# The Mamba-2 scan of a hybrid decoder step regrouped: sample state on GpSimd, mask in PSUM, gate and group norm inside the scan

## The chip, the core and the metric

The kernel runs on one core of a Trainium2 chip. The time is that of the device, in microseconds. Five engines have instruction streams of their own and meet only through semaphores: TensorE (PE in the profile; its weight loads PEld), Vector (DVE), ScalarE (ACT), GpSimd (POOL) and SyncE (SP), which here issues weight loads. Engines compute from SBUF (128 partitions) and from PSUM, eight banks of 128 x 512 floats, which TensorE writes.

## What is computed

One step of a two-layer decoder for a prompt of 256 tokens and 8 sample sequences of one new token each, with the same weights: Mamba-2 mixer, dense SwiGLU, a gated MLP mixer, a mixture of experts. The change lies in the mixer of layer 0. Of its reference:

```python
proj = h @ w_in                      # z, x/B/C, dt
xbc = silu(causal_dwconv(xpad, conv_w, conv_b, L))
dt = softplus(dt_raw + dt_bias);  a_neg = -exp(a_log)
# prompt, in chunks of 128 tokens:
la_cs = cumsum(dt * a_neg)
decay = exp(where(causal, la_cs[i] - la_cs[j], -inf))
y = (C_i . B_j * decay) @ (x * dt) + C @ h_prev * exp(la_cs)
# sample, one token on a carried state hs of 64 x 128 a head:
hs = exp(dt * a) * hs + (x * dt) B^T
y = C . hs
# both:
y = (y + d_skip * x) * silu(z)
y = y * rsqrt(mean(y * y over a group of 512) + eps) * gnorm_w
out = y @ w_out
```

There are 32 heads of 64 channels in 4 groups; B and C are shared by the 8 heads of a group. The new sample states are outputs too (8 x 32 x 64 x 128 floats, 8 MB in, 8 MB out).

## The kernel before

Channels lie on partitions, the 264 tokens (256 and 8) on the free axis. Every matmul in full precision is three: weights and activations are each split into a rounded first part and the rest. For a weight tile of 128 x 2048, ScalarE makes the first part (`split_1`, L377), Vector the second by a subtraction (`split_2`, L389); in the later stages GpSimd does a quarter of that subtraction (also L389). `dense_tile` multiplies one output tile (L938 to L940).

The mixer runs in these stages. The projection's x, B and C tiles with the convolution (24 tiles, Vector's L1405). Then the **scan**: 16 steps t, each two heads of the prompt and the same 128 channels of the 8 samples, and beside each step one z tile of the projection. Then the gate, the group norm and the output projection of 8 tiles m (`out_proj`), the residual (L1583) and the next norm.

One scan step on the engines: TensorE spreads the summed log decay of two heads over the partitions (`log_decay`, L1031) into a bank; Vector subtracts the column's own value and clamps at 0 (`segments`, L1508, four of 128x128); ScalarE takes the exponentials (L686, L690); Vector multiplies by C (L1519) and by the masked C.B product (L1522); TensorE makes y of step t-1, and Vector adds D x (`y_out`, L1495). For the samples: ScalarE multiplies each of the 8 states by its decay into one of 4 buffers (`hd`, L725), Vector adds B times x dt (L1537) into the state in SBUF, and then sums state times C for each of the 8 samples in an instruction with an accumulator (L1542). A nop signals `y_sample` (L1547). GpSimd's queue then stores the new state (L543) and loads the state of step t+2 into one of three slots `st` (L511). B and C of a group, which every partition needs, are spread by TensorE with a one-hot matmul (L1084) and copied by ScalarE (L709, `sbc`) at every fourth step. There GpSimd also scales x dt by the decay to the chunk's end (`weighted`, L520), for the prompt's state.

After the 16 steps ScalarE takes silu of all of z (L731), Vector multiplies (L1553), ScalarE squares, TensorE sums the squares over a group (L1095), and group by group: square root, reciprocal (L1343), scaling (L1561), the split into two parts (L745, L1567). The last rows of the convolution's input are transposed (L1104) and copied out (L1573) in between. The order on each engine is that of the code; there is no scheduler. The functions that the change touches:

## Time and profile before

| | us |
|---|---|
| median of three runs (1813.16 to 1816.39) | 1815.25 |
| profiled execution | 1813.57 |
| its span | 1811.5 |
| before the scan's head | 0 to 127.4 |
| head of the scan, up to the first sample step | 127.4 to 149.2 |
| from the first to the last sample step | 149.2 to 290.4 |
| gate, group norm, first two output tiles | 290.4 to 340.1 |
| rest of the output projection and next norm | 340.1 to 396.6 |
| dense SwiGLU, second layer, final norm | 396.6 to 1811.5 |

The stages are cut at events of the trace: the first and last `y_sample` signal, the square sum of the second output tile, the last part of the norm's result. Busy times of an engine are the union of its instructions' times; an instruction's own duration holds any time in which it was started and held up.

### The profile page before, as it was taken

Reading aid. Unit: us, or ns where it says so; the run is one execution under the profiler, and the core shown is the slowest. Engines: PE = TensorE matmul, PEld = TensorE weight load, DVE = VectorE, ACT = ScalarE, POOL = GpSimd, SP = SyncE. Lnnn points to the kernel's source line nnn. Section 1 sums busy time; section 2 is a strip of 40 time slices with the busy share of each in tenths; the row PEclk is TensorE's granted clock in tenths of the full one; section 3 lists DMA queues with packets and bytes.
Section 4 is the critical chain, followed back from the end, with each engine's and each line's share of the span. In section 5 each row is a group of like instructions: output and inputs, shape, how many; then the busy total and the mean of one; then the engine's idle time right before and its main releaser. Section 6 shows DMA issues by size and latency. Waiting matters only on the chain.

```text
span 1811.5 us, 26186 instructions
## 1 busy us (share of the span) xinstructions
PE 1676.7 (93%) x9438; PEld 1435.7 (79%) x9438; DVE 1350.5 (75%) x1733; ACT 1094.9 (60%) x1093; POOL 227.9 (13%) x140
## 2 busy tenths in 40 slices
PE   5898884879999899979999999999999999999995
PEld 4887773869999898958888888888888888888883
DVE  5797788544444676468979878889789888888985
ACT  5555555334443463347767777677777777777774
POOL 1002211025444222300000000000000000000000
PEclk9988787989999999979999999999999999999997
DMA  6345563356647544439999999999999999999995
GB/s 180 117 144 152 165 169 96 106 162 187 172 135 205 187 150 130 144 131 374 356 362 386 352 379 372 357 385 364 349 394 353 372 379 354 377 370 351 392 356 186
DMA packets 246213, 482.38 MB, mean 266 GB/s; under 512 B 10659, under 2 KB 151203, under 8 KB 245835
## 3 DMA queue, kind: packets, MB, share of 16 engines
q1 hardware_dynamic: 233152, 448.00, 70.0%
q0 software_dynamic: 7152, 26.03, 5.3%
q10 hardware_dynamic: 5838, 7.41, 1.2%
q8 instruction: 45, 0.74, 0.2%
q14 instruction: 26, 0.21, 0.0%
HBM read 463.80 MB, written 17.80 MB: 266 GB/s over the span
## 4 chain that ended last, share of the span: by engine, by line
PE 85%; DVE 8%; ACT 3%; DMA 2%; issue 1%; DVEq 0%; SPq 0%; ACTq 0%; POOLq 0%
PE bank L1296 12%; PE bank L1298 12%; PE bank L1297 12%; PE bank L938 8%; PE bank L939 8%; PE bank L940 8%; PE bank L1318 6%; PE bank L1317 6%; PE bank L1319 6%; PE bank L1270 1%; ACT part L377 1%; DVE part L389 1%; PE bank L1084 1%; DVE arena L1405 1%; DVE rs L1343 1%
## 5 line engine op out<-in xcount | busy, mean ns | idle before, releaser
L1896 DVE TENSOR_TENSOR raw_r<-raw_w,part 128x2048 fp32r<-128x2048 f32 x336 | 759.4, 2290 | 129.9 <-ACT part L851 119.0
L851 ACT ACTIVATE part<-raw_w 128x2048 fp32r<-128x2048 f32 x336 | 636.6, 1917 | 164.6 <-DMA raw_w<-in_moe_w_gu_dram 118.3
L1296 PE MATMUL bank<-part,xh 128*128 128x512 f32 x896 | 358.3, 400 | 1.5 <-DVE xl L1851 1.5
L1298 PE MATMUL bank<-part,xl 128*128 128x512 f32 x896 | 354.3, 395 | 0.0
L1297 PE MATMUL bank<-raw_r,xh 128*128 128x512 f32 x896 | 354.3, 395 | 0.0
L938 PE MATMUL bank<-ah,part 128*128 128x264 f32 x928 | 278.5, 300 | 11.4 <-DVE al L1356 8.0
L940 PE MATMUL bank<-al,part 128*128 128x264 f32 x928 | 269.2, 290 | 0.0
L1296 PEld LDWEIGHTS bank<-part,xh 128*128 128x128 f32 x896 | 168.4, 188 | 41.3 <-issue 1.9
L1298 PEld LDWEIGHTS bank<-part,xl 128*128 128x128 f32 x896 | 168.3, 188 | 41.2
L389 DVE TENSOR_TENSOR raw_r<-raw_w,part 128x1536 fp32r<-128x1536 f32 (+2 forms) x65 | 120.7, 1859 | 106.2 <-ACT part L377 105.7
L1297 PEld LDWEIGHTS bank<-raw_r,xh 128*128 128x128 f32 x896 | 168.6, 188 | 39.2
L938 PEld LDWEIGHTS bank<-ah,part 128*128 128x128 f32 x928 | 182.2, 196 | 19.7 <-issue 17.0
L389 POOL TENSOR_TENSOR raw_r<-raw_w,part 128x512 fp32r<-128x512 f32 (+1 forms) x62 | 148.1, 2393 | 300.5 <-ACT part L377 300.5
L940 PEld LDWEIGHTS bank<-al,part 128*128 128x128 f32 x928 | 181.1, 195 | 0.0
L1317 PE MATMUL bank<-part,hEh 128*128 128x512 f32 x448 | 180.3, 402 | 0.0
L377 ACT ACTIVATE part<-raw_w 128x2048 fp32r<-128x2048 f32 (+1 forms) x93 | 167.5, 1811 | 17.6 <-PE bank L940 11.6
L1318 PE MATMUL bank<-raw_r,hEh 128*128 128x512 f32 x448 | 177.0, 395 | 0.0
L1319 PE MATMUL bank<-part,hEl 128*128 128x512 f32 x448 | 176.8, 395 | 0.0
L939 PE MATMUL bank<-ah,raw_r 128*128 128x264 f32 x608 | 174.8, 287 | 0.0
L939 PEld LDWEIGHTS bank<-ah,raw_r 128*128 128x128 f32 x608 | 117.1, 193 | 0.0
L581 POOL DMA_INDIRECT sum_d<-moe,sidx x8 | 12.7, 1586 | 719.0 <-ACT moe L887 719.0
L1319 PEld LDWEIGHTS bank<-part,hEl 128*128 128x128 f32 x448 | 84.0, 187 | 20.5
(361 smaller groups left out, 2315.5 us busy)
## 6 DMA issues: line engine op xcount, KB each, us to landing
raw_w<-in_moe_w_gu_dram SPq DMA_DIRECT2D x227, 1024.0 KB, 5.6
raw_w<-in_moe_w_down_dram SPq DMA_DIRECT2D x112, 1024.0 KB, 5.0
raw_w<-in_ffn_w_gu_dram SPq DMA_DIRECT2D x44, 512.0 KB, 5.3
raw_w<-in_ssd_w_in_dram SPq DMA_DIRECT2D x20, 1024.0 KB, 5.2
raw_w<-in_sgu_w_in_dram SPq DMA_DIRECT2D x16, 1024.0 KB, 5.6
raw_w<-in_ffn_w_down_dram SPq DMA_DIRECT2D x16, 704.0 KB, 4.9
raw_w<-in_state_ssm_dram POOLq DMA_DIRECT2D x16, 512.0 KB, 5.9
out_dram<-raw_w POOLq DMA_DIRECT2D x16, 512.0 KB, 3.9
```

Source lines behind the costliest of these rows:

```text
L389: eng.tensor_tensor(second_half(n, a, b), raw_w[:, q, a:b], first_half(n, a, b).bitcast(F32), ALU.subtract).then_inc(S("part2_pool" if poo ...
L851: act.activation(first_half(ND + n, 0, SLOT), raw_w[:, q, :], ACT.Copy).then_inc(S("part1"), 1)
L938: mm(out, w[0], x[0], start=start, stop=False)
L939: mm(out, w[1], x[0], start=False, stop=False)
L940: return mm(out, w[0], x[1], start=False, stop=stop)
L1296: mm(out, xh[:, k, :], w[0][:, kk, c], start=(k == 0), stop=False)
L1297: mm(out, xh[:, k, :], w[1][:, kk, c], start=False, stop=False)
L1298: ins = mm(out, xl[:, k, :], w[0][:, kk, c], start=False, stop=(k == DT - 1))
L1317: mm(out, hEh[:, kf, :], w[0][:, kk, c], start=(kf == 0), stop=False)
L1318: mm(out, hEh[:, kf, :], w[1][:, kk, c], start=False, stop=False)
L1319: ins = mm(out, hEl[:, kf, :], w[0][:, kk, c], start=False, stop=(kf == ET - 1))
L1896: tt(second_half(ND + n, 0, SLOT), raw_w[:, q, :], first_half(ND + n, 0, SLOT).bitcast(F32), ALU.subtract).then_inc(S("part2"), 1)
```

## The change

Sample outputs come from the **old** state: since the new state is decay times old state plus x dt times B, its product with C is decay times (old state . C) plus x dt times (B . C). B . C is a scalar for each sample and group and is worked out once (during convolution tile 12), summed over partitions by one matmul, and put into x together with D. Vector's eight summed products (L1630) read the old state and the result is scaled by the decay (L1636, L1637). The new state is made by GpSimd in three instructions of 128x1024 a step: `drive` = B times x dt (L574), state times decay (L576), their sum (L579); the last two wait for `y_sample` of their step, since Vector must have read the old state. Then `h_new` is signalled, and SyncE, not GpSimd, stores the state and loads the next one, two steps between two weight loads.

B and C go to DRAM once and are spread over the partitions by DMA from GpSimd's queue (`spread`, L553), instead of by TensorE and ScalarE. The causal mask is added to the log decay in PSUM, as 0 or -2^100, by one more matmul; the column's own value is the bias of ScalarE's exponential (L737, four of 128x128), so the clamped differences on Vector go. The log decay is kept as two rounded rows on 64 partitions.

The gate is taken in the step: ScalarE's tanh of z/2 (L748), Vector's (tanh + 1) z (`z_out`, L1580) and the product with y (`gated`, L1587); squares (L723) and their sums follow two steps later. The first two groups are normed during steps 10 to 15, the last two after the scan (L1592, L1660, L1600, L1606). The output projection starts with tiles 0 and 1 over the eight channel tiles that are already normed (`out_first`). The convolution's last rows are transposed between the later output tiles (`conv_rows`) and copied and stored there (`conv_out`, L1671); Vector waits for that store ahead of the next norm.

The diff, cut to its core:

```diff
+            def states(t):
+
+                sp.wait_ge(S("h_new"), t + 1)
+                sp.dma_start(h_out[t], st[:, t % SB]).then_inc(S(f"so{t % SB}"), 16)
+                if t + SB - 1 < IT:
+                    if t >= 1:
+                        sp.wait_ge(S(f"so{(t - 1) % SB}"), 16 * ((t - 1) // SB + 1))
+                    state_in(t + SB - 1)
...
+                if n == 10:
+                    sp.wait_ge(S("start_over"), 1)
+                    for t in range(SB - 1):
+                        state_in(t)
+                if 17 <= n < 25:
+                    states(2 * n - 34)
+                    states(2 * n - 33)
...
+                pool.dma_start(dst, bc_d[:, 512 * w + P * g:512 * w + P * g + P].unsqueeze(0).to_broadcast((P, NS, P))
+                               ).then_inc(S(sem), 16)
...
+                if t % 4 == 2 and g + 1 < G:
+                    weighted(g + 1)
+                pool.wait_ge(S(f"st{t % SB}"), 16 * (t // SB + 1))
+                pool.wait_ge(S("sbb_in"), 16 * (g + 1))
+                pool.wait_ge(S("y_sample"), max(t, 1))
+                own.did(pool.tensor_tensor(drive[g // 3], sbb, dtx[:, t, :].unsqueeze(2).to_broadcast((P, NS, P)), ALU.mult))
                 pool.wait_ge(S("y_sample"), t + 1)
-                pool.dma_start(h_out[t], st[:, t % SB]).then_inc(S(f"so{t % SB}"), 16)
-                if t + SB - 1 < IT:
-                    if t >= 1:
-
-                        pool.wait_ge(S(f"so{(t - 1) % SB}"), 16 * ((t - 1) // SB + 1))
-                    state_in(t + SB - 1)
-            split_2(pool, 22, True)
-            pool.wait_ge(S("ncv_ready"), 1)
-            pool.dma_start(o[3][0, 0], ncv[0:3, :]).then_inc(S("conv_out"), 16)
-            pool.dma_start(o[5][0, :, 2, :], ncv[3:11, :]).then_inc(S("conv_out"), 16)
-            for n in range(23, SSD_TILES):
-                split_2(pool, n, True)
-            for k in range(SB):
-                pool.wait_ge(S(f"so{k}"), 16 * len(range(k, IT, SB)))
-            pool.wait_ge(S("conv_out"), 48)
-            pool.wait_ge(S("fin_out"), 16 * G)
+                own.did(pool.tensor_tensor(st[:, t % SB], st[:, t % SB], sexp[:, t, 1, :].unsqueeze(2).to_broadcast((P, NS, P)),
+                                           ALU.mult))
+                own.settle()
+                own.did(pool.tensor_tensor(st[:, t % SB], st[:, t % SB], drive[g // 3], ALU.add))
+                own.settle()
+                pool.nop().then_inc(S("h_new"), 1)
+                if t % 4 == 3 and g + 1 < G:
+                    spread(sbb, 0, g + 1, "sbb_in")
...
-                    for b in range(NS):
-                        n = NS * t + b
-                        if n >= HB:
-                            act.wait_ge(S("upd"), n - HB + 1)
-                        act.activation(hd[:, n % HB, :], st[:, t % SB, b, :], ACT.Copy,
-                                       scale=sexp[:, t, 1, b:b + 1]).then_inc(S("decayed"), 1)
...
+                    act.activation(ce[:, t % 2], psum[7][:, 0:256].rearrange("p (h i) -> p h i", h=2), ACT.Exp).then_inc(S("el_ready"), 1)
...
+                    for h in range(2):
+                        for c in range(2):
+                            act.activation(ex[t % 2][:, 2 * h + c, :], psum[2 + t % 2][:, 256 * h + P * c:256 * h + P * c + P],
+                                           ACT.Exp, bias=nla[:, c, 2 * t + h:2 * t + h + 1]).then_inc(S("ex_ready"), 1)
...
+                    act.activation(th, psum[(CT + t - 1) % 2][:, 0:T], ACT.Tanh, scale=0.5).then_inc(S("th_ready"), 1)
...
+                if t >= 2:
+                    square(t - 2)
+                if t % 2 == 1 and t < IT - 1:
+                    split_1(act, 15 + t // 2)
+                if t == 10:
+                    act.wait_ge(S("gms_ready"), 1)
+                    act.activation(rs[:, :, :], rs[:, :, :], ACT.Sqrt).then_inc(S("groot_ready"), 1)
...
+                out = psum[2 + t % 2]
+                mm(out[:, :], identr[:, :], maskr[:, :].unsqueeze(1).to_broadcast((P, 4, P)), start=True, stop=False)
                 for h in range(2):
-                    ins = mm(psum[2 + t % 2][:, 256 * h:256 * h + 256], col1(2 * t + h), LAT, start=True, stop=True)
+                    sel = selr[:, 2 * t + h:2 * t + h + 1].to_broadcast((2 * H, P))
+                    mm(psum[7][:, P * h:P * h + P], sel, LATr[:, P:2 * P], start=True, stop=True)
+                    ins = mm(out[:, 256 * h:256 * h + 256], sel, LATr[:, :], start=False, stop=(h == 1))
...
+            def out_first():
+
+                pe.wait_ge(S("z_ready"), IT)
+                both = [None, None]
+                for m in range(2):
+                    both[m] = weight(20 + m)
+                    for k in range(8):
+                        pe.wait_ge(S("yg2"), k + 1)
+                        product(psum[m][:, 0:T], [u[:, k, :] for u in both[m]], (zh[:, k, :], zl[:, k, :]), k == 0, False)
+                    if m == 0:
+                        group_square(IT - 1)
+                for k in range(8, IT):
+                    pe.wait_ge(S("yg2"), k + 1)
+                    for m in range(2):
+                        ins = product(psum[m][:, 0:T], [u[:, k, :] for u in both[m]], (zh[:, k, :], zl[:, k, :]), False, k == IT - 1)
+                        if k == IT - 1:
+                            ins.then_inc(S("o_mm"), 1)
+
...
+                dve.wait_ge(S("th_ready"), u + 1)
+                if u == 12:
+                    dve.wait_ge(S("h_new"), 12)
+                stt(out=zT[:, u, :], in0=th, scalar=1.0, in1=psum[(CT + u) % 2][:, 0:T],
+                    op0=ALU.add, op1=ALU.mult).then_inc(S("z_ready"), 1)
...
+                    z_out(t - 1)
+                    y_out(t - 1)
...
+                    for b in range(NS):
+                        own.settle(1)
+                        own.did(dve.tensor_tensor_reduce(junk[:, b % 2], st[:, t % SB, b, :], sbc[:, g % 2, b, :], 1.0, 0.0,
+                                                         ALU.mult, ALU.add, ys[:, b:b + 1]))
...
+                    step(tt(ys, ys, sexp[:, t, 1, :], ALU.mult))
+                    own.did(tt(xbc[:, t, NP_:T], xbc[:, t, NP_:T], ys, ALU.add))
+                    own.settle()
+                    dve.nop().then_inc(S("y_sample"), 1)
...
-                for b in range(NS):
-                    n = NS * t + b
-                    dve.wait_ge(S("decayed"), n + 1)
-                    stt(out=st[:, t % SB, b, :], in0=sbc[:, 0, b, :], scalar=dtx[:, t, b:b + 1], in1=hd[:, n % HB, :],
-                        op0=ALU.mult, op1=ALU.add).then_inc(S("upd"), 1)
...
+                if t == 10:
+                    mean_square(1)
+                if t == 11:
+                    dve.wait_ge(S("groot_ready"), 1)
+                    own.did(dve.reciprocal(rs[:, :, :], rs[:, :, :]))
+                if 11 <= t < 15:
+                    scaled(2 * t - 22)
+                    scaled(2 * t - 21)
+                if 12 <= t < 16:
+                    second_part_z(2 * t - 24)
+                    second_part_z(2 * t - 23)
...
+            for g in (2, 3):
+                own.did(dve.reciprocal(rs[:, g % 2, :], rs[:, g % 2, :]))
+                for n in range(4 * g, 4 * g + 4):
+                    scaled(n)
+                for n in range(4 * g, 4 * g + 4):
+                    second_part_z(n)
...
+            def ahead_out(m):
+
+                if m:
+                    split_2(dve, 22 + m)
+                if m >= 3:
+                    conv_out(m - 3)
+
+            residual(1, ahead_out)
+            conv_out(5)
+            dve.wait_ge(S("conv_out"), 80)
```

On GpSimd, beside the third and fourth step of the scan, stood the stores and loads of the sample states and the weighted products (row ends name the semaphores waited for):

```order
L543 DMA out_dram<-raw_w 128x8x128 [waits y_sample]
L511 DMA raw_w<-in_state_ssm_dram 128x8x128 [waits so1]
L543 DMA out_dram<-raw_w 128x8x128 [waits part1,y_sample]
L511 DMA raw_w<-in_state_ssm_dram 128x8x128 [waits so2]
L520 TENSOR_TENSOR scratch<-raw_w,arena 128x512 [waits misc,xdt_ready,wend_ready]
L520 TENSOR_TENSOR scratch<-raw_w,arena 128x512 x2
```

and now, from step 1 to the start of step 2:

```order
L574 TENSOR_TENSOR arena<-raw_w,arena 128x1024 [waits pool_own,y_sample,sbb_in,st1]
L576 TENSOR_TENSOR raw_w<-raw_w,arena 128x1024 [waits y_sample]
L579 TENSOR_TENSOR raw_w<-raw_w,arena 128x1024 [waits pool_own]
L545 TENSOR_TENSOR scratch<-raw_w,arena 128x512 [waits pool_own,misc,xdt_ready,wend_ready]
L545 TENSOR_TENSOR scratch<-raw_w,arena 128x512 x2
L574 TENSOR_TENSOR arena<-raw_w,arena 128x1024 [waits y_sample,sbb_in,st2]
```

The DMAs moved to SyncE, and three products and sums of 128x1024 took their place.

On Vector, one step of the scan with a weight split (L389) read, from the end of the step before it (the pair L1542 stands eight times):

```order
L1545 SCALAR_TENSOR_TENSOR arena<-arena,small 128x8
L1519 TENSOR_TENSOR arena<-arena 128x256
L1522 TENSOR_TENSOR arena<-arena,raw_w 128x512
L1508 TENSOR_SCALAR arena<-bank,arena 128x128 x4
L1495 SCALAR_TENSOR_TENSOR arena<-arena,small,bank 128x256
L389 TENSOR_TENSOR part<-raw_w,part 128x2048
L1537 SCALAR_TENSOR_TENSOR raw_w<-raw_w,arena,sq 128x128 x8
L1542 ISA arena<-raw_w 128x128
L1542 ISA arena 128x1
```

and now, from the gate product of one step to the first summed product of the next (the pair L1630 stands eight times):

```order
L1587 TENSOR_TENSOR arena<-arena 128x264
L1636 TENSOR_TENSOR arena<-arena 128x8
L1637 TENSOR_TENSOR arena<-arena 128x8
L399 TENSOR_TENSOR part<-raw_w,part 128x2048
L1614 TENSOR_TENSOR arena<-arena 128x256
L1619 TENSOR_TENSOR arena<-arena,raw_w 128x512
L1580 SCALAR_TENSOR_TENSOR arena<-arena,bank 128x264
L1570 SCALAR_TENSOR_TENSOR arena<-arena,small,bank 128x256
L1630 ISA arena<-raw_w 128x128
L1630 ISA arena 128x1
```

The clamped differences (L1508) and the updates (L1537) are gone; the gate (L1580, L1587) and two small products came.

On Vector, from the last sample product to the first weight split of the output projection, there stood the gate product for all tiles and then the norm of a group, four times; its beginning:

```order
L1545 SCALAR_TENSOR_TENSOR arena<-arena,small 128x8
L1495 SCALAR_TENSOR_TENSOR arena<-arena,small,bank 128x256
L389 TENSOR_TENSOR part<-raw_w,part 128x2048
L1553 TENSOR_TENSOR arena<-arena 128x264 x16
L1341 TENSOR_SCALAR rs<-bank 128x264
L1343 RECIPROCAL rs<-rs 128x264
L1561 SCALAR_TENSOR_TENSOR arena<-arena,V,rs 128x264 x4
L1573 COPY raw_w<-bank 11x512 x6
```

and now all of it up to the second of the two groups left:

```order
L1637 TENSOR_TENSOR arena<-arena 128x8
L1606 TENSOR_TENSOR zl<-arena,zh 128x264 x2
L1580 SCALAR_TENSOR_TENSOR arena<-arena,bank 128x264
L1570 SCALAR_TENSOR_TENSOR arena<-arena,small,bank 128x256
L1587 TENSOR_TENSOR arena<-arena 128x264
L1592 TENSOR_SCALAR rs<-bank 128x264 x2
L1660 RECIPROCAL rs<-rs 128x264
L1600 SCALAR_TENSOR_TENSOR arena<-arena,V,rs 128x264 x4
L1606 TENSOR_TENSOR zl<-arena,zh 128x264 x4
```

One gate product is left there instead of sixteen, two groups instead of four, and the copies of the convolution's rows (L1573) have left.

## Rows read from the trace of the kernel before

**Rows 1.** Stretches (us): span, then busy PE, PEld, DVE, ACT, POOL; PE clock; DMA.

```profile
127.40:149.20 21.80, 21.33 (x107) 18.33 (x108) 10.98 (x38) 8.95 (x20) 6.13 (x6) 0.66 0.19 61
149.20:290.40 141.20, 112.48 (x735) 98.11 (x733) 117.25 (x483) 77.78 (x190) 31.84 (x35) 0.81 0.59 166
290.40:340.10 49.70, 30.19 (x153) 23.16 (x154) 35.81 (x66) 22.44 (x44) 1.98 (x3) 0.80 0.13 35
340.10:396.60 56.50, 44.17 (x323) 41.61 (x321) 23.57 (x30) 17.61 (x22) 5.58 (x2) 0.88 0.69 186
```

**Rows 2.** The signal `y_sample`: durations min/median/max (ns), first and last start (us).

```profile
L1547 DVEq EVENT_SEMAPHORE  x16: 21/21/21, 149.2 to 290.4; - x16
```

**Rows 3.** Groups from 149.2 to 290.4: busy us, mean ns | idle before, releaser.

```profile
L725 ACT ACTIVATE sq<-raw_w,arena 128x128 f32<-128x128 f32 x120 | 37.9, 391 | 25.7 <-DVE raw_w L1537 25.7
...
L1537 DVE SCALAR_TENSOR_TENSOR raw_w<-raw_w,arena,sq 128x128 f32<-128x128 f32 x120 | 33.9, 352 | 7.1 <-ACT sq L725 7.1
L1542 DVE CUSTOM_DVE_ANT_0 arena<-raw_w 128x128 f32<-128x128 f32 x120 | 27.6, 289 | 0.6 <-issue 0.6
L389 DVE TENSOR_TENSOR part<-raw_w,part 128x2048 fp32r<-128x2048 f32 x7 | 16.0, 2292 | 8.8 <-ACT part L377 8.8
L1508 DVE TENSOR_SCALAR arena<-bank,arena 128x128 f32<-128x128 f32 x56 | 15.8, 345 | 1.5
L1522 DVE TENSOR_TENSOR arena<-arena,raw_w 128x512 f32<-128x512 f32 x15 | 10.3, 684 | 0.0
...
L1519 DVE TENSOR_TENSOR arena<-arena 128x256 f32<-128x256 f32 x15 | 6.4, 426 | 3.3 <-DVE arena L1545 3.3
```

**Rows 4.** Timeline, two meetings of GpSimd and Vector: start us, duration us, instruction.

```profile
399.65 1.29 POOL L389 TENSOR_TENSOR raw_r<-raw_w,part 128x512 fp32r<-128x512 f32 x1 [12.83 <-ACT part L377]
399.68 2.87 DVE L389 TENSOR_TENSOR raw_r<-raw_w,part 128x1536 fp32r<-128x1536 f32 x1 [2.52 <-ACT part L377]
...
403.12 1.76 DVE L389 TENSOR_TENSOR raw_r<-raw_w,part 128x1536 fp32r<-128x1536 f32 x1 [0.23 <-ACT part L377]
403.16 2.87 POOL L389 TENSOR_TENSOR raw_r<-raw_w,part 128x512 fp32r<-128x512 f32 x1 [2.23 <-ACT part L377]
```

**Rows 5.** Timeline, Vector's instructions beside the weighted products of GpSimd.

```profile
127.41 3.09 POOL L520 TENSOR_TENSOR scratch<-raw_w,arena 128x512 f32<-128x512 f32 x3 [94.59 <-ACT part L377]
127.73 0.87 DVE L1489 TENSOR_TENSOR arena<-arena 128x128 f32<-128x128 f32 x1
...
220.44 3.04 POOL L520 TENSOR_TENSOR scratch<-raw_w,arena 128x512 f32<-128x512 f32 x3
220.93 0.48 DVE L1495 SCALAR_TENSOR_TENSOR arena<-arena,small,bank 128x256 f32<-128x256 f32 x1 [0.15 <-DVE arena L1508]
...
222.67 0.97 DVE L1537 SCALAR_TENSOR_TENSOR raw_w<-raw_w,arena,sq 128x128 f32<-128x128 f32 x1 [1.26 <-ACT sq L725]
```

**Rows 6.** Timeline of the group norm, and the chain's row at output tile 1.

```profile
301.24 1.28 ACT L742 ACT_TABLE_LOAD   x1
302.99 1.80 DVE L1343 RECIPROCAL rs<-rs 128x264 f32<-128x264 f32 x1 [3.10 <-ACT rs L742]
304.83 1.71 DVE L1561 SCALAR_TENSOR_TENSOR arena<-arena,V,rs 128x264 f32<-128x264 f32 x4
...
323.35 1.46 DVE L1567 TENSOR_TENSOR zl<-arena,zh 128x264 fp32r<-128x264 f32 x4
...
340.12 0.45 PE bank L928 x2
```

**Rows 7.** Timeline, the convolution's last rows: eight transposes, two bank copies.

```profile
301.82 1.04 PE L1104 MATMUL bank<-ident,arena 128*11 128x128 f32 x8
...
310.04 1.28 DVE L1573 COPY raw_w<-bank 11x512 f32<-11x512 f32 x2 [0.27 <-PE bank L1104]
```

**Rows 8.** DMA issues: engine, count, KB each, median us from issue to landing.

```profile
raw_w<-in_state_ssm_dram POOLq DMA_DIRECT2D x16, 512.0 KB, 5.9
...
out_dram<-raw_w POOLq DMA_DIRECT2D x1, 36.0 KB, 2.0
```

More of the change, by code:

```diff
@@ L599, in _ @@
             for k, row in enumerate(("ssd_dt_bias", "ssd_a_log", "ssd_d")):
-                act.dma_start(hrow[k:k + 1, :], i[row]).then_inc(S("v_in"), 16)
+                for w in range(2):
+                    act.dma_start(hrow[k:k + 1, H * w:H * w + H], i[row]).then_inc(S("v_in"), 16)
             act.wait_ge(S("pool_own"), 4)
@@ L677, in _, with first_parts, square @@
             fin_out = o[2][0, 0].rearrange("(g t w) q n -> g (w q) t n", g=G, w=2)
-            misc = 4
             split_1(act, 14)
+            def first_parts(a, b):
+                for n in range(a, b):
+                    act.wait_ge(S("yg_ready"), n + 1)
+                    act.activation(zh[:, n, :], zT[:, n, :], ACT.Copy).then_inc(S("yg1"), 1)
+            def square(n):
+                act.wait_ge(S("gated"), n + 1)
+                if n >= 2:
+                    act.wait_ge(S("sq_used"), n - 1)
+                act.activation(sq[:, n % 2, :], zT[:, n, :], ACT.Square).then_inc(S("sq_ready"), 1)
@@ L1017, in _ @@
                     pe.wait_ge(S("cbm_ready"), 2)
+                if n == 14:
+                    pe.wait_ge(S("cb_ready"), 1)
+                    mm(psum[6][:, 0:G * NS], ones[0:NS, :], cbd.rearrange("p g b -> p (g b)"), start=True, stop=True
+                       ).then_inc(S("ssd_mm"), 1)
                 if n >= 12:
@@ L1090, in _ @@
[L1090 to L1106 removed]
+                if t >= 2:
+                    group_square(t - 2)
@@ L1114, in out_proj @@
                         pe.wait_ge(S("x_ready"), xbase + m - 1)
-                    for c in range(per):
+                    for c in range(per if n > 1 or m >= 2 else 0):
                         w = weight(n0 + per * m + c)
@@ L1488, in _ @@
             dve.wait_ge(S("sexp_ready"), 2)
-            step(tt(dtx, xbc[:, 0:IT, NP_:T], sexp[:, :, 0, :], ALU.mult))
+            dve.wait_ge(S("ssd_mm"), 6)
+            over_b = (P, IT, NS)
+            xs = xbc[:, 0:IT, NP_:T]
+            own.did(tt(dtx, xs, sexp[:, :, 0, :], ALU.mult))
+            own.settle()
+            own.did(tt(xs, xs, dcol.unsqueeze(2).to_broadcast(over_b), ALU.mult))
+            for g in range(G):
+                own.did(tt(junk[:, 0, 32 * g:32 * g + 32].rearrange("p (t b) -> p t b", t=4), dtx[:, 4 * g:4 * g + 4, :],
+                           psum[6][:, NS * g:NS * g + NS].unsqueeze(1).to_broadcast((P, 4, NS)), ALU.mult))
+            own.settle()
+            step(tt(xs, xs, junk[:, 0, :].rearrange("p (t b) -> p t b", t=IT), ALU.add))
             dve.wait_ge(S("cbm_ready"), 2)
@@ new lines, in mean_square, with scaled @@
+            def mean_square(g):
+                dve.wait_ge(S("sq_used"), 4 * g + 4)
+                own.did(ts(rs[:, g % 2, :], psum[5 if g == 3 else 6][:, 0:T], float(G) / DI, 4.0 * EPS, ALU.mult, ALU.add))
+                own.settle()
+                dve.nop().then_inc(S("gms_ready" if g % 2 else "gms_used"), 1)
+            def scaled(n):
+                g = n // 4
+                own.settle()
+                stt(out=zT[:, n, :], in0=zT[:, n, :], scalar=V[:, GN + n:GN + n + 1], in1=rs[:, g % 2, :],
+                    op0=ALU.mult, op1=ALU.mult).then_inc(S("yg_ready"), 1)
@@ L1539, in _ @@
-                for b in range(NS):
-                    dve.wait_ge(S("upd"), NS * t + b + 1)
-                    own.settle(1)
-                    own.did(dve.tensor_tensor_reduce(junk[:, b % 2], st[:, t % SB, b, :], sbc[:, 1, b, :], 1.0, 0.0,
-                                                     ALU.mult, ALU.add, ys[:, b:b + 1]))
-                own.settle()
-                step(stt(out=xbc[:, t, NP_:T], in0=xbc[:, t, NP_:T], scalar=dcol[:, t:t + 1], in1=ys,
-                         op0=ALU.mult, op1=ALU.add))
```

407 lines of the change are left out of this document (198 added, 209 removed).

## The prediction

> **What bounds the kernel now.** First the busy time by stretch [rows 1]: the scan, 141.2 us from 149.2 to 290.4, has Vector (DVE) busy for 117 us, TensorE for 112 at a granted clock of 0.81, ScalarE for 78, GpSimd for 32. Then the sixteen signals that end a step's sample part [rows 2]: first 149.2, last 290.4, so 15 steps of 9.41 us. Then Vector's groups inside a step [rows 3]: the eight state updates (33.9 us for 120, 2.26 a step), the eight summed products (27.6, 1.84), the four clamped differences (0.345 each), the weight split (2.29, every second step). The updates wait for ScalarE's decay, whose own idle time (25.7 us) is put down to the updates: with four buffers the two hold each other. So Vector is the bound, with ScalarE tied to it, and a step is worth what it takes off Vector. From 290.4 to 340.1 TensorE is busy for 30 of 49.7 us [rows 1]: gate, group norm and the first two output tiles, one after another, until the square sum of the second [rows 6].
>
> **What the change takes from Vector and adds to GpSimd.** Out of a step go the updates (2.26) and the clamped differences (1.4); the decay leaves ScalarE (8 x 0.39 [rows 3]). Into Vector's step come the gate from the projection's bank (taken as the 0.48 of the bank-reading row in [rows 5]), the gate product (at most the 0.43 of the 128x256 product [rows 3]) and two 128x8 products (0.4 together, an estimate below that row). Vector alone would need: 0.43 and 0.68 for the two decay products, 0.48 gate, 0.48 y, 1.84 sums, 0.43 gate product, 0.4, and 7 splits in 15 steps, 1.07: 5.8, with waits for its own results 6.2.
>
> GpSimd gets three products or sums of 128x1024 a step. Its 128x512 product with a repeated operand takes 3.09/3 = 1.03 us [rows 5]; the one with two full operands 1.15 once it may run (403.16 to the end of its 2.87, less Vector's end at 404.88) [rows 4]. Doubled: 2 x 2.06 + 2.30 = 6.4 us a step.
>
> **They do not run beside each other.** In [rows 4] the same two instructions meet twice. Where GpSimd starts first, Vector's split lasts 2.87 instead of 1.76; where Vector starts first, GpSimd's lasts 2.87 instead of 1.15. The later one waits for all of the other. [rows 5] show it at other shapes: a 128x128 product at 127.73 takes 0.87 while GpSimd runs, a state update at 222.67 takes 0.97 instead of 0.35 and ends with GpSimd's last product (220.44 + 3.04 = 223.48). At 220.93, beside the same GpSimd products, an instruction with one input in a bank takes its usual 0.48. So what excludes the two is two SBUF inputs on Vector, and of the new step only the gate and y are free of it: 5.8 - 0.96 = 4.85 us of Vector's step exclude GpSimd. The step is then 4.85 + 6.4 = 11.25, plus 0.25 for moments in which neither is ready (Vector settling its two 128x8 products): **11.5 us instead of 9.41**. No row has a summed product (which writes an accumulator) beside a GpSimd instruction; I take it as held since it too reads two SBUF tiles, and the rival below says what it gives if not. The Trainium skill, SBUF — State Buffer, "Who interferes with whom", states that any Vector instruction with two SBUF inputs contends with a GpSimd one that reads SBUF, and that the loser blocks fully; by that rule the summed products are held too. The trace agrees for three forms (0.87, 0.97, 2.87).
>
> Ends of a step: 10.5 if GpSimd runs all three at 2.03 and Vector's instructions hold it only for their issue distance (4.4, an estimate); 12.8 at 2.3 each and 1 us of gaps. A second price from the skill: GPSIMD Engine Reference, "Elementwise — side-by-side cycle accounting", gives 4497 ns for 2048 elements; halved, an estimate of 2.25, and the 15 steps would be about 5 us longer than by my rows.
>
> What else lies in the 15 steps: the weighted products of groups 1 to 3, 3 x 3.09 = 9.3 (before they mostly fell on waits; now they exclude Vector), 8 scalings and 8 second parts of the norm moved into steps 11 to 15 (16 x 0.43 = 6.9, with the sqrt's two table loads in step 10 taken as 8; 6 to 14), and GpSimd's B and C spreads, whose landing (5.9 for as many bytes [rows 8]) a drive product must wait out three times while Vector goes on: 4 (0 to 6). Sum: 172.5 + 9.3 + 8 + 4 = **194 us against 141.2**.
>
> ScalarE is no bound: 77.8/15 = 5.2 a step [rows 1], less 3.1, plus about 2 for four exponentials, tanh and square. TensorE: 7.5 a step [rows 1], less two log-decay matmuls and the broadcasts, plus mask, five selections and a square sum, about the same. SyncE: the state's loads and stores now stand between the weights of tiles 16 to 24, behind waits for new states. Weight n goes out after new state 2n-32 and is split in step 2n-29: three steps for a load of 1 MB; hidden, and if not, its landing.
>
> **Ahead of the scan.** About a dozen small Vector instructions join (doubled log-decay rows, rounded copies, mask, the B.C sums, x times D): each 0.1 to 0.43; some hidden, I take 3.2 us before the scan and 1.9 at its head. There Vector is idle for half of 21.8 us [rows 1], waiting for broadcast B and C to pass TensorE and ScalarE. Now it needs its head work (1.9), the split (2.3), the two decay products (1.1), the sums and small ones (2.4): 7.8. First sample step at 127.4 + 3.2 + 7.8 = 138.4 instead of 149.2, last at 138.4 + 194 = 332 instead of 290.4.
>
> **The tail.** After the last sample step two GpSimd instructions are left; the last gate product comes about 5 us in; half of output tile 0 and the last square sum follow (2.5); mean square 0.45; table load 1.28 [rows 6] and a sqrt of 528 columns, 0.7; then for the two last groups reciprocal 1.80, scalings 1.71, second parts 1.46 [rows 6], twice: 9.9; then TensorE's last products, 1, and waits between, 1. **22 instead of 49.7** (19 to 25): both tiles done at 354 instead of 340.1.
>
> **After it.** Tile 2's weight is split only behind all this: ScalarE's split ends about when Vector's last second part does, Vector's 2.29 follows: 2.4. The 24 transposes of the conv rows, 0.13 each [rows 7], now lie between TensorE's output tiles: 3.3. Three bank copies stand between Vector's residuals (0.64 each [rows 7]), of which 1.3 are late. And Vector waits ahead of the norm for the last conv rows to be stored: copy, GpSimd's issue, landing 2.0 for the 36 KB store [rows 8], of which the norm's own square sum covers half: 3, with all of GpSimd's next splits behind it. Sum 10 (6 to 14).
>
> Total: 354 - 340.1 + 10 = +24 us on the profiled execution's own 1813.6: **1838**. That execution lies 1.7 us under the median of the three (1815.25); the measurement can tell about 0.2%, 3.6 us. The breakeven is a step of 11.5 - 24/15 = 9.9 us.
>
> **Rivals.** (1) *Summed products pass.* If they run beside GpSimd, 1.84 x 15 = 27.6 us go: 1810. For: no row shows them held. Against: every two-input form that a row shows is held. (2) *GpSimd runs beside Vector.* If exclusion decided only where both start together, or only for long Vector instructions, GpSimd's chain of 6.4 + 0.8 of waits would set the step: 7.5 with TensorE near it; 15 x 7.5 + 9.3 + 4 = 126, so 264 for the last sample step, 22 and 10 behind it: 296 against 340.1, which is 1813.6 - 44 = 1769. It decides from 9.9 us a step down. Against it: 0.87 and 0.97 are short instructions, not started together with GpSimd's. (3) *State slots.* With three slots, state t+2 is loaded only once step t's new state is complete: about 8 us after the sample signal when Vector holds up GpSimd, then issue and 5.9 to landing [rows 8]: 14.3; Vector asks for it 11.5 + 2 to 4 after that signal. The margin is about nothing; if 1.5 a step come on top: 1860.
>
> **Chances.** Exclusion for all two-input forms 0.60, time 1838, own range 1810 (every term at its low end) to 1866 (step 12.8 and the other terms half way up); rival 1 0.13; rival 2 0.15; rival 3 0.10; others 0.02. The range 1790 to 1866 takes in the first, rival 1, most of rival 3, and mixtures, and leaves out rival 2 but for its slow end. Faster by over 0.2%: rival 2, half of rival 1, a little of the first: 0.25. Same 0.10. Slower 0.65.
>
> **What would show it.** The distance of the sample signals: 11 to 12 us for the first case, under 9.9 for a gain. GpSimd's 128x1024 instructions: 2.1 to 2.3 where Vector reads a bank, 2.5 to 4.5 where it does not; the summed products: some far over their 0.29 in each step. Vector's idle time ending with the state's load would speak for rival 3. The tail should last about 22 us, the conv rows' store should end a wait ahead of the norm. I am wrong if GpSimd's and Vector's two-input instructions overlap in full, or if the tail's gain is above 45 us.

## The result: 1.7% slower, and the profile after

The changed kernel takes 1844.9 us (median of four runs, 1844.0 to 1845.9) against 1814.2 for the kernel before: ratio 1.0171, 95% interval 1.0153 to 1.0189. The prediction said 1838, from 1790 to 1866, slower. In the profiled execution (1842.2 us of span against 1811.5) the whole difference arises between the head of the scan and the norm behind the output projection, whose last part ends at 428.6 instead of 396.6 us. The four stretches of [rows 1] now read, with the same columns (span, then busy PE, PEld, DVE, ACT, POOL; clock; DMA):

```profile
127.40:142.90 15.50, 11.82 (x57) 8.40 (x57) 14.37 (x46) 7.35 (x14) 0.00 (x0) 0.77 0.39 123
142.90:338.80 195.90, 124.93 (x744) 105.27 (x742) 141.56 (x369) 54.61 (x132) 118.25 (x60) 0.76 0.57 137
338.80:362.40 23.60, 16.68 (x100) 15.60 (x100) 17.57 (x26) 7.60 (x13) 4.30 (x2) 0.78 0.08 23
362.40:428.60 66.20, 50.00 (x349) 46.66 (x349) 31.13 (x40) 19.95 (x24) 4.60 (x6) 0.83 0.69 177
```

The head is 6 us shorter and the tail 26 us, as meant; the output projection behind it is 10 us longer; and the scan lasts 195.9 us instead of 141.2. There Vector holds instructions for 141.6 us, though it was given less to do, and GpSimd for 118.3 instead of 31.8. Vector's groups of the new step, over all steps (durations min/median/max in ns, then first and last start in us; the first two rows read a bank, the others two SBUF tiles):

```profile
L1570 DVE SCALAR_TENSOR_TENSOR arena<-arena,small,bank x16: 467/474/480, 151.0 to 343.9; 128x256 f32<-128x256 f32 x16
L1580 DVE SCALAR_TENSOR_TENSOR arena<-arena,bank x16: 415/417/429, 147.7 to 343.5; 128x264 f32<-128x264 f32 x16
L1614 DVE TENSOR_TENSOR arena<-arena x16: 410/426/2608, 139.8 to 334.0; 128x256 f32<-128x256 f32 x16
L1619 DVE TENSOR_TENSOR arena<-arena,raw_w x16: 677/682/2834, 140.1 to 334.4; 128x512 f32<-128x512 f32 x16
L1630 DVE CUSTOM_DVE_ANT_0 arena<-raw_w x128: 277/284/1972, 140.7 to 337.9; 128x128 f32<-128x128 f32 x128
```

And the timeline of one step without a weight split (start, duration; the reads of the accumulators, most of the summed products and what follows them are left out):

```profile
168.36 1.90 POOL L576 TENSOR_TENSOR raw_w<-raw_w,arena 128x1024 f32<-128x1024 f32 x1 [1.98 <-DVEq L1639]
168.38 2.16 DVE L1614 TENSOR_TENSOR arena<-arena 128x256 f32<-128x256 f32 x1 [0.15 <-DVE arena L1637]
170.34 2.41 POOL L579 TENSOR_TENSOR raw_w<-raw_w,arena 128x1024 f32<-128x1024 f32 x1
170.47 2.83 DVE L1619 TENSOR_TENSOR arena<-arena,raw_w 128x512 f32<-128x512 f32 x1
173.01 2.04 POOL L574 TENSOR_TENSOR arena<-raw_w,arena 128x1024 f32<-128x1024 f32 x1 [0.27 <-POOL raw_w L579]
173.22 0.41 DVE L1580 SCALAR_TENSOR_TENSOR arena<-arena,bank 128x264 f32<-128x264 f32 x1
173.56 0.47 DVE L1570 SCALAR_TENSOR_TENSOR arena<-arena,small,bank 128x256 f32<-128x256 f32 x1
174.30 0.91 DVE L1630 CUSTOM_DVE_ANT_0 arena<-raw_w 128x128 f32<-128x128 f32 x1 [0.27 <-DVE arena L1570]
175.13 0.28 DVE L1630 CUSTOM_DVE_ANT_0 arena<-raw_w 128x128 f32<-128x128 f32 x1
175.34 0.28 DVE L1630 CUSTOM_DVE_ANT_0 arena<-raw_w 128x128 f32<-128x128 f32 x1
...
177.15 0.17 DVE L1637 TENSOR_TENSOR arena<-arena 128x8 f32<-128x8 f32 x1
```

This is the picture of [rows 4, 5]. The decay products start with GpSimd's instructions and end just behind them (170.54 after 170.26, 173.30 after 172.75); the bank readers beside L574 keep 0.41 and 0.47; the first summed product is held until 175.05, the seven others run. In a step with a split it is the split that is held first, and then GpSimd's sum by the split:

```profile
177.47 4.03 DVE L399 TENSOR_TENSOR part<-raw_w,part 128x2048 fp32r<-128x2048 f32 x1 [0.15 <-DVE arena L1637]
179.43 4.29 POOL L579 TENSOR_TENSOR raw_w<-raw_w,arena 128x1024 f32<-128x1024 f32 x1
```

The split takes 2.29 alone, the sum 2.34. So the decay products are not held in every step, and their median is the plain time. But wherever in this scan one of Vector's instructions with two SBUF tiles starts while a product or sum of GpSimd runs, it ends only behind it.

### The profile page after: what moved, and what is told of

The parts are those of the page before. It is cut to its first block, busy times and chain, and to the rows that moved or that the text cites. A ratio compares the mean times of both kernels' runs of the same rounds, so it can differ in the third digit from the quotient of the medians.

```text
span 1842.2 us, 25638 instructions
## 1 busy us (share of the span) xinstructions
PE 1667.4 (91%) x9328; PEld 1427.7 (78%) x9328; DVE 1363.0 (74%) x1587; ACT 1052.0 (57%) x992; POOL 314.0 (17%) x167
## 4 chain that ended last, share of the span: by engine, by line
PE 82%; DVE 8%; DMA 3%; ACT 3%; issue 3%; POOL 1%; SPq 0%; DVEq 0%; ACTq 0%; POOLq 0%
PE bank L1347 11%; PE bank L1348 11%; PE bank L1349 11%; PE bank L963 8%; PE bank L964 8%; PE bank L965 8%; PE bank L1369 6%; PE bank L1368 6%; PE bank L1370 6%; DVE arena L1630 2%; DMA raw_w<-in_ssd_w_in_dram 2%; PE bank L1321 1%; ACT part L390 1%; DVE part L399 1%; DVE arena L1600 1%
## 5 line engine op out<-in xcount | busy, mean ns | idle before, releaser
L963 PE MATMUL bank<-ah,part 128*128 128x264 f32 x928 | 282.3, 304 | 13.1 <-DVE al L1407 9.8
L612 POOL DMA_INDIRECT sum_d<-moe,sidx x8 | 12.7, 1591 | 719.4 <-ACT moe L912 719.4
L399 DVE TENSOR_TENSOR part<-raw_w,part 128x2048 fp32r<-128x2048 f32 x28 | 71.2, 2543 | 39.2 <-ACT part L390 38.4
```

The costliest lines, as they stand in the source:

```text
L399: eng.tensor_tensor(second_half(n, a, b), raw_w[:, q, a:b], first_half(n, a, b).bitcast(F32), ALU.subtract).then_inc(S("part2_pool" if poo ...
L963: mm(out, w[0], x[0], start=start, stop=False)
```

## Experiments

The scan of each kernel is read from the signals that end a step's sample part, as in [rows 2]. Three of them, for the changed kernel, the one with a single spread of B, and the one without the state's sums:

```profile
L1639 DVEq EVENT_SEMAPHORE  x16: 21/21/21, 142.9 to 338.8; - x16
```

```profile
L1637 DVEq EVENT_SEMAPHORE  x16: 21/21/21, 140.1 to 328.7; - x16
```

```profile
L1631 DVEq EVENT_SEMAPHORE  x16: 21/21/21, 143.1 to 287.2; - x16
```

All runs together. "Plain step" is the third of the fifteen, which has neither a split nor weighted products. The time is a median; scan and step are read from the one profiled execution of each kernel, which can lie up to 6 us from it (1821.7 for two of three instructions, 1785.2 without state sums):

| kernel | time | against before | scan | plain step |
|---|---|---|---|---|
| before | 1813.7 to 1815.2 | | 141.2 | |
| changed | 1844.9 | 1.0171 | 195.9 | 9.1 |
| spreads in runs of 4 KB | 1835.5 | 1.0119 | 191.3 | 9.1 |
| one spread of B | 1834.3 | 1.0124 | 188.6 | 9.1 |
| same, copy for the product | 1828.0 | 1.0064 | 178.0 | 8.3 |
| same, two of three instructions | 1816.6 | 1.0001 | 172.5 | 7.4 |
| same, half the state | 1808.9 | 0.9975 | 158.5 | 6.5 |
| same, no state sums | 1791.1 | 0.9885 | 144.1 | 6.2 |
| first parts later | 1833.6 | 1.0111 | 183.6 | 9.1 |
| state on Vector | 1801.9 | 0.9933 | 163.5 | 6.7 |
| state on Vector, first parts later | 1786.0 | 0.9841 | 150.8 | 6.7 |

### The spread in longer runs

```diff
-        bc_d = nc.dram_tensor("bc_d", [NS, 2 * G * P], F32)
+        bc_d = nc.dram_tensor("bc_d", [2 * G, NS * P], F32)
...
-                pool.dma_start(dst, bc_d[:, 512 * w + P * g:512 * w + P * g + P].unsqueeze(0).to_broadcast((P, NS, P))
+                pool.dma_start(dst.rearrange("p b n -> p (b n)"), bc_d[4 * w + g:4 * w + g + 1, :].to_broadcast((P, NS * P))
...
```

> B and C lie in DRAM by group and then by sample, so that a partition's 4 KB of one spread are one run instead of eight runs of 512 bytes; nothing else changes. In the changed kernel GpSimd stands still after a B spread for 10.66, 10.03 and 13.19 us until it has landed. Theory A (the scan is the sum of what Vector and GpSimd may not do at once; while GpSimd waits for a spread Vector goes on and uses the time): the landing falls from about 14 us to about 6, but only the part of the wait that Vector cannot fill goes, 1 to 4 us each: 1834 to 1842. Theory B (the spreads' landing is most of what was lost, through the states that then come late to Vector, 11.9 us idle at step 5): three times 7 to 8 us go, 1821 to 1824. If the landing stays at 14 us, the size of the runs has nothing to do with it.

It took 1835.5, 9.4 us less than the changed kernel, inside theory A's 1834 to 1842. The rows of the spreads, ahead of the scan and in it, and of the loads beside them (KB, median us to landing), first of the changed kernel, then of this one:

```profile
raw_w<-in_ssd_w_in_dram SPq DMA_DIRECT2D x5, 1024.0 KB, 8.4
raw_w<-bc_d POOLq DMA_DIRECT2D x3, 512.0 KB, 10.6
...
raw_w<-in_state_ssm_dram SPq DMA_DIRECT2D x12, 512.0 KB, 5.4
...
raw_w<-bc_d POOLq DMA_DIRECT2D x5, 512.0 KB, 14.0
```

```profile
raw_w<-in_ssd_w_in_dram SPq DMA_DIRECT2D x6, 1024.0 KB, 5.2
raw_w<-bc_d POOLq DMA_DIRECT2D x3, 512.0 KB, 5.5
...
raw_w<-in_state_ssm_dram SPq DMA_DIRECT2D x13, 512.0 KB, 5.5
...
raw_w<-bc_d POOLq DMA_DIRECT2D x5, 512.0 KB, 8.2
```

The same bytes land in 5.5 and 8.2 us instead of 10.6 and 14.0. Short runs alone do not explain the slow landing: the state's load has as many bytes and, sample by sample, runs of 512 bytes too, but every partition reads its own, and it lands in 5.4. Why a spread of short runs, in which all partitions read the same eight, takes so much longer is not shown. The scan gained only 4.6 of the 9.4 us. The rest came in a place that no theory named: between 85 and 130 us the projection's weights land in 5.2 us instead of 8.4, and the first sample step ends at 137.5 instead of 142.9. In all kernels with runs of 512 bytes it ends between 140.1 and 145.7, though they do the same work up to there, and in the three with 4 KB between 136.2 and 137.5.

### One spread of B

```diff
-                pool.wait_ge(S("sbb_in"), 16 * (g + 1))
+                pool.wait_ge(S("sbb_in"), 16)
...
-                if t % 4 == 3 and g + 1 < G:
-                    spread(sbb, 0, g + 1, "sbb_in")
```

> B is spread once, for group 0, and all groups use it (the new states of groups 1 to 3 are therefore those of a wrong B); the C spreads stay. Theory A (Vector and GpSimd exclude each other, and Vector fills the waits for a spread): group 1 of the scan took 48.1 us with a spread and group 0 45.2 without one, so about 3 us each, 9 in all: 1836, from 1830 to 1841. Theory B (the waits of 10.66, 10.03 and 13.19 us are lost in full): 1811.

1834.3: theory A (1836), not B (1811). Beside a respread the changed kernel shows GpSimd and then Vector standing:

```profile
184.30 1.79 POOL L553 DMA_DIRECT2D raw_w<-bc_d  x2 [0.57 <-POOL raw_w L579]
196.75 1.89 POOL L574 TENSOR_TENSOR arena<-raw_w,arena 128x1024 f32<-128x1024 f32 x1 [10.66 <-issue]
```

```profile
208.66 0.84 DVE L1630 CUSTOM_DVE_ANT_0 arena<-raw_w 128x128 f32<-128x128 f32 x1 [11.90 <-DMA raw_w<-in_state_ssm_dram]
```

Vector's 11.90 us look like the price, but they are not: while GpSimd waited, Vector ran the step before in 4.6 us, with nothing to exclude it. The two steps together took 27.8 us; in the kernel without respreads the same two take 9.1 and 14.0, 23.1. Three respreads cost 7.3 us of scan; most of the rest of the 10.6 us lies ahead of the first sample signal (140.1 here, 142.9 in the changed kernel).

### How much of GpSimd's work the step pays for

Four kernels, all with one spread of B, take that work away piece by piece.

```diff
-                own.did(pool.tensor_tensor(st[:, t % SB], st[:, t % SB], sexp[:, t, 1, :].unsqueeze(2).to_broadcast((P, NS, P)),
-                                           ALU.mult))
+                own.did(pool.tensor_copy(st[:, t % SB], sbb))
```

> With one spread of B, GpSimd's second instruction of a step, state times decay (two inputs, 1.90 us), is replaced by a copy of B of the same 128x1024 (one input); the new states are therefore wrong. How long the copy takes no trace here shows; 0.9 to 1.9 is the bound from the 128x512 products. Exclusion by two inputs on both sides: Vector's decay product, which stood behind state times decay at the head of a step (2.16 us at 168.38 where its plain time is 0.43), comes back to 0.43 beside the copy, and the time falls as if the instruction were left out (see the next kernel). Exclusion by any GpSimd instruction on SBUF: the decay product stays held until the copy ends, and the step shortens by 1.9 less the copy's length only.

Of GpSimd and Vector in this kernel, at the head of the same step:

```profile
169.57 1.04 POOL L576 COPY raw_w<-raw_w 128x1024 f32<-128x1024 f32 x1 [2.39 <-DVEq L1636]
```

```profile
169.60 1.29 DVE L1611 TENSOR_TENSOR arena<-arena 128x256 f32<-128x256 f32 x1 [0.15 <-DVE arena L1634]
```

The copy has one input and holds Vector's decay product all the same, 1.29 us instead of 0.43, until it ends at 170.61. The plain step fell by 0.84 us, about what the copy is shorter than the product (1.90 less 1.04). So one SBUF input on GpSimd's side is enough to exclude; on Vector's side the bank readers, which have one, were not held.

```diff
-                own.did(pool.tensor_tensor(st[:, t % SB], st[:, t % SB], sexp[:, t, 1, :].unsqueeze(2).to_broadcast((P, NS, P)),
-                                           ALU.mult))
```

> With one spread of B, GpSimd's second instruction of a step, state times decay, is left out (the new states are wrong), the two others stay. If the step is the sum of what excludes each other, 1.9 us go from each step that Vector and GpSimd set; the half state took 3.2 off and gained 30 us of scan over 15 steps, so 1.9 gives 18: 1816, from 1808 to 1822. If the chain of GpSimd after the sample signal set the step, it would be 1.9 x 15 = 28: 1806.

1816.6, as the sum foretold; the plain step lost 1.7 of the 1.9 us.

```diff
-                own.did(pool.tensor_tensor(st[:, t % SB], st[:, t % SB], drive[g // 3], ALU.add))
+                own.did(pool.tensor_tensor(st[:, t % SB, 0:4], st[:, t % SB, 0:4], drive[g // 3][:, 0:4], ALU.add))
```

(and the two products alike)

> As with one spread of B, but GpSimd makes the new state of 4 samples of 8, so its three instructions are 128x512 (the states of the other samples go out as they came in). Theory A, the sum of the two engines: 4.85 + 3.2 + 0.25 = 8.3 us a step where the whole state gives 11.5, so 3.2 x 15 = 48 us under the kernel with one spread, about 1788, and only a few us above the kernel without the state's sums, where TensorE is the bound. If GpSimd's own chain were the bound and Vector ran beside it, the step would fall to TensorE's as well, but with Vector's instructions at their plain durations; if neither were, nothing would move.

1808.9 instead of 1788: the expectation missed. The plain step lost 2.5 us where 3.2 were expected: part of what went had run beside the bank readers anyway (the halved L574 ends at 172.08, before the first summed product starts at 172.18). The scan lost only 30 us instead of 48. Four steps took almost no part, where the expectation had all fifteen set by the two engines: the first (11.4, now 10.9) and those behind steps 6 (9.1, now 8.7), 10 (10.5 in both) and 11 (22.0, now 21.5). In addition the first sample step ended 5.6 us later than in the kernel with one spread.

```diff
-                own.did(pool.tensor_tensor(drive[g // 3], sbb, dtx[:, t, :].unsqueeze(2).to_broadcast((P, NS, P)), ALU.mult))
...
-                own.did(pool.tensor_tensor(st[:, t % SB], st[:, t % SB], drive[g // 3], ALU.add))
```

> The three GpSimd instructions of a step that make the new state are left out, and B's respreads (the state goes out as it came in); signals, stores and loads stay. Theory A: Vector's step falls to its own 6.2 us and TensorE's 7.5 to 8 become the bound, 15 x 8 plus the norm and the weighted products 133 instead of 195.9: about 1782, from 1772 to 1792; the 128x256 product of the decay (1.16 us mean) is back at 0.42, the two-column scalings (4.66) at 0.9. Theory C (the step is long for another reason, TensorE's chain from gate to tanh or the state's loads): the step stays above 10 us and the time above 1820.

1791.1, inside theory A's range and far from C's. Against the kernel with one spread, the whole of GpSimd's three instructions costs 44.5 us of scan, 43 of the time. The scan stayed above the 133 expected. What is left is a plain step of 6.2 us, in which TensorE is busy throughout, and steps with a split of 10 to 12, in which Vector waits for ScalarE's first part (13.4 us in all), and that for TensorE (30.6). In this scan (busy us, mean ns | idle before, releaser):

```profile
L399 DVE TENSOR_TENSOR part<-raw_w,part 128x2048 fp32r<-128x2048 f32 x7 | 17.2, 2462 | 13.4 <-ACT part L390 13.4
L390 ACT ACTIVATE part<-raw_w 128x2048 fp32r<-128x2048 f32 x7 | 13.4, 1909 | 30.6 <-PE bank L957 30.6
```

### The first parts of the norm one step later

```diff
+                if 12 <= t < 16:
+                    first_parts(2 * t - 24, 2 * t - 22)
                 if t % 2 == 1 and t < IT - 1:
                     split_1(act, 15 + t // 2)
...
-                if 11 <= t < 15:
-                    first_parts(2 * t - 22, 2 * t - 20)
```

> One move in the changed kernel: on ScalarE the first parts of the normed tiles (two a step from step 11 on) stand behind the exponentials and the tanh of the following step instead of ahead of them. Theory D (in step 11 TensorE stood 9 us, since the next exponentials stood behind first parts that waited for Vector's split, reciprocal and scaling; the steps after it alike, by less): the four steps from 11 to 15, 64.9 us, get 8 to 12 us shorter, 1832 to 1838. Theory E (the added work on Vector itself, held by GpSimd, sets these steps): 1842 to 1847.

1833.6: theory D. In the changed kernel ScalarE's and TensorE's rows behind step 11, and under them those of the same exponentials' mask matmul with the first parts moved:

```profile
284.39 0.83 ACT L716 ACTIVATE zh<-arena 128x264 fp32r<-128x264 f32 x2 [7.93 <-DVE arena L1600]
285.12 0.37 ACT L732 ACTIVATE arena<-bank 128x256 f32<-128x256 f32 x1
...
285.63 0.76 PE L1061 MATMUL bank<-maskr,identr 128*128 128x512 f32 x1 [10.73 <-ACT arena L732]
```

```profile
277.64 0.47 PE L1061 MATMUL bank<-maskr,identr 128*128 128x512 f32 x1 [1.98 <-ACT arena L732]
```

ScalarE waited 7.93 us for Vector's split, reciprocal and scaling, with the next step's exponentials queued behind; TensorE, which needs their bank, stood for 10.73. Moved, it stands for 1.98, and the step behind step 11 takes 13.0 us instead of 23.3.

### The new state on Vector, and the best version

```diff
+                    for b in range(NS):
+                        dve.wait_ge(S("decayed"), NS * t + b + 1)
+                        stt(out=st[:, t % SB, b, :], in0=sbb[:, b, :], scalar=dtx[:, t, b:b + 1], in1=drive[g // 3][:, b, :],
+                            op0=ALU.mult, op1=ALU.add).then_inc(S("h_new"), 1)
...
+                        act.activation(drive[g // 3][:, b, :], st[:, t % SB, b, :], ACT.Copy, scale=sexp[:, t, 1, b:b + 1]
+                                       ).then_inc(S("decayed"), 1)
```

> The changed kernel with the new state made as before the change: ScalarE makes the eight decayed states (into the buffer that was drive), Vector adds B times x dt to each, after the step's sample signal; GpSimd keeps the weighted products and the spreads (with runs of 4 KB). All else of the change stays. Theory A (what GpSimd did excluded Vector, so 6.15 us a step on GpSimd cost more than 2.3 on Vector): without the sums on GpSimd the kernel took 1791 with steps of 8.8; 2.3 us a step come to Vector, of which about half lies in its waits for TensorE: 1800, from 1790 to 1812, faster than before the change. Rival F: the eight decays put ScalarE's exponentials late and TensorE with them, so that the step is no better than the 9.4 before: 1815 to 1825.

1801.9, ratio 0.9933 (0.9916 to 0.9949): the change with its state made where it was before is faster than the kernel before, and 43 us faster than the changed kernel. Part of that comes with the spreads of 4 KB: against the kernel that has these and the state on GpSimd (1835.5) it is 33.6 us, 27.8 of them in the scan.

> The state on Vector and the first parts later, together, and one more edit: ahead of the next norm Vector waits only for the first four of the six copied banks to be stored, for the others ahead of the dense SwiGLU. By A and D the gains add up: 1800 less about 8 (of the 19.5 us step 11 without GpSimd's sums about 6 are TensorE's standing, and 1 each in the next ones) less 3 (the wait of 2.95 for that store): 1789, from 1780 to 1800. If D is wrong, 1797; if the two remove the same wait, 1795.

Its further edit (the stores of the last two of the six banks now signal `sbc1`):

```diff
-            dve.wait_ge(S("conv_out"), 80)
+            dve.wait_ge(S("conv_out"), 48)
             norm(1, IT)
+            dve.wait_ge(S("sbc1"), 64)
```

1786.0, ratio 0.9841 (0.9815 to 0.9868), 1.6% faster than the kernel before and the fastest of all. The gains add: 12.7 us of scan from the first parts, and 1.8 from the store's wait, not the 3 expected, since the norm then waits for TensorE's square sum. Its first row in the kernel with the state on Vector, and in this one:

```profile
377.25 0.43 DVE L1391 TENSOR_SCALAR rs<-bank 128x264 f32<-128x264 f32 x1 [2.96 <-DMA out_dram<-arena]
```

```profile
364.89 0.43 DVE L1392 TENSOR_SCALAR rs<-bank 128x264 f32<-128x264 f32 x1 [1.16 <-PE bank L953]
```

Its scan has TensorE busy for 117 us and Vector for 125 of 151:

```profile
136.20:287.00 150.80, 117.37 (x744) 99.40 (x742) 124.79 (x489) 91.76 (x260) 12.22 (x14) 0.84 0.65 179
287.00:309.50 22.50, 18.00 (x100) 16.68 (x100) 15.55 (x34) 7.57 (x13) 0.00 (x0) 0.72 0.09 24
```

## Why the prediction was right, and where its sum was not

The mechanism was the forecast's own: Vector and GpSimd take turns, all two-input forms alike, and the gain of the tail does not pay for it. Rival 1 is out, since summed products are held (284 ns as a rule, up to 1972, and 0.91 above). Rival 2 is out: decay products, splits, sums and scalings that start while GpSimd computes are all held, short ones too. Rival 3, the state's slots, shows only behind a respread (two waits, 16.0 us with the 11.90): in the kernel with one spread Vector never waited for a state's load.

By terms the sum was less exact than its end. The first row and the last two are measured in the changed kernel, the spreads as the difference of two kernels, the others in the kernel with one spread, whose steps are 9.1 us without a split, 12.4 with one (12.1 and 12.7), 14.0 with split and weighted products:

| term | predicted | measured | from |
|---|---|---|---|
| first sample step ends | 138.4 | 142.9 | signals |
| 15 steps | 172.5 | 161.9 | 8 x 9.1 + 7 x 12.4 + 2.3 for the first |
| weighted products | 9.3 | 4.8 | 3 x (14.0 - 12.4) |
| norm inside the scan | 8 (6 to 14) | 22 | last five steps, 74.1 less 52.1 |
| spreads | 4 (0 to 6) | 7.3 | 195.9 - 188.6 |
| tail | 22 | 23.6 | 338.8 to 362.4 |
| behind it | 10 | 9.7 | 66.2 less 56.5 |

*The step* was put at 11.5 and is 10.8 on average. GpSimd's part was right (6.4; in the step shown 168.36 to 175.05, 6.7 with its gaps), but Vector's 4.85 was the sum of durations, and a held instruction needs less than its duration once it is let go: L1614 ended 0.28 us after L576 (plain 0.43), L1619 0.55 after L579 (plain 0.68), and the summed products follow each other at 0.21. The prediction had named this among the reasons for its lower end, 10.5. *The weighted products* (3.6 us in the scan) cost 1.6 a step more than a step with a split alone, where the prediction set them wholly on the path. They partly filled time in which GpSimd would have waited: 1.98 us for the sample signal in these steps, 2.42 and 4.44 in the two with a split alone, which also hold a DMA issue of 0.90.

*The norm* is the term that failed, beyond its own bound. The prediction counted 16 scalings and second parts and the table loads. It left out the reciprocal of 528 columns (3.44 us), and it did not follow ScalarE's queue, where first parts that wait for Vector stand ahead of the next exponentials, and TensorE behind these: moving them gave back 12.3 us of scan. Exclusion adds to it, which the prediction did not apply to the moved instructions:

```profile
297.28 4.66 DVE L1600 SCALAR_TENSOR_TENSOR arena<-arena,V,rs 128x264 f32<-128x264 f32 x2
301.87 2.46 DVE L1606 TENSOR_TENSOR zl<-arena,zh 128x264 fp32r<-128x264 f32 x2
```

Two scalings that take 0.90 alone take 4.66 beside L576 and L579. Without the state's sums the last five steps still take 55.8 us, where three plain steps of that kernel (6.3 on average) and two with a split (10.4) make 39.7. So some 16 of the 22 us stay without GpSimd's sums, and some 6 go with them, an estimate from these steps.

*The spreads* were priced by the state's load (5.9, [rows 8]), which has as many bytes, in runs of 512 bytes too, but is no broadcast; in the scan they land in 14.0. That costs 7.3 us, a little over the bound. *The head* was late by 4.5 us, and the kernels with 4 KB runs, at 136.2 to 137.5, show that this too is the spreads': they slow the weights that land beside them. *The tail* and *what follows* came out as worked out, as sums. Of the parts the wait for the conv rows' store was 2.95, but without it only 1.8 came back (3 predicted); TensorE's granted clock was 0.83 there instead of 0.88, whose share no run separates:

```profile
419.39 0.43 DVE L1392 TENSOR_SCALAR rs<-bank 128x264 f32<-128x264 f32 x1 [2.95 <-DMA out_dram<-arena]
```

So a step and weighted products too dear by 15 us met a norm, spreads and a head too cheap by 22; that the time is within 7 us of the forecast is in part luck. The sign of 11 to 12 us between sample signals does not show as it stands: they lie 4.6 to 23.3 us apart, since respreads and norm fall between them. Two small sums of the prediction are off without effect: 24 transposes of 0.13 make 3.1, not 3.3, and the four terms of the head 7.7, not 7.8.

The Trainium skill's rule (SBUF — State Buffer, "Who interferes with whom"), that two SBUF inputs on Vector contend with a GpSimd instruction that reads SBUF and that one of them blocks fully, is borne out in every form that met GpSimd here, with one GpSimd input (1.29 us beside the copy) as with two (2.16 and 2.83). From the 4497 ns that the Trainium skill (GPSIMD Engine Reference, "Elementwise — side-by-side cycle accounting") gives for 2048 elements, the prediction took half as an estimate for 128x1024, 2.25 us; measured are 1.90 with a repeated operand and 2.34 with two full ones, nearer to the 2.06 and 2.30 that the rows of before gave.

## What to carry to other kernels

Work given to GpSimd ran freely here only beside Vector's bank readers; beside Vector instructions that read two SBUF tiles add the two engines' times, and ask whether GpSimd needs more time for it than Vector (here 6.1 us against 2.3 to 3). A wait put into an engine's queue ahead of work for the next step delays whoever needs that work: place it behind. A broadcast is not priced by a plain load of as many bytes in equally short runs (14.0 us against 5.4 here): give it long runs, and count what lands beside it as part of its price.

## What the runs showed of the hardware

- Vector's instructions that read a bank and one SBUF tile kept their time over the whole scan, beside GpSimd too (at most 429 and 480 ns).
- A GpSimd copy with one input excludes Vector's two-input products as well (1.29 us instead of 0.43).
- A held Vector instruction ended 0.28 to 0.55 us after its release, less than its own duration (0.43 and 0.68).
- A broadcast of 512 KB from DRAM in runs of 512 bytes landed in 10.6 to 14.0 us, in runs of 4 KB in 5.5 to 8.2, and 1 MB weight loads beside the ones ahead of the scan in 8.4 and 5.2. A plain load of 512 KB in runs of 512 bytes landed in 5.4.
